# Three loads of the input moved from SyncE's DMA queue to ScalarE's, at the start of an eight-core encoder block

## What was changed

The three input loads leave SyncE's instruction stream and its queue, and become the first three instructions of ScalarE, on ScalarE's own queue. Their data, places, sizes and semaphores stay. SyncE goes on to slab 1 right behind the small vectors.

```diff
@@ block.sync @@
                 sp.dma_start(place(key), slabs[i]).then_inc(loaded(key)[0], 16)
                 if i == 0:
                     sp.dma_start(vec[:], vecs).then_inc(vec_loaded, 16)
-                    for part, ks in enumerate(X_PARTS):
-                        sp.dma_start(ib[:, ks, :], x_t[:, ks, :]).then_inc(x_loaded[part], 16)
                 if i == 1:
                     sp.dma_start(pair_eye, late_halves[:, EYE:EYE + P]).then_inc(real_loaded, 16)
@@ block.scalar @@
             step = Steps(act, act_step)
             a = nc.scalar.activation
+            for part, ks in enumerate(X_PARTS):
+                act.dma_start(ib[:, ks, :], x_t[:, ks, :]).then_inc(x_loaded[part], 16)
             act.wait_ge(lam_e, 1)
             a(lam[:, 1, :], lam[:, 0, :], ACT.Exp).then_inc(lam_e, 1)
```

## What the kernel has to compute

```python
def rmsnorm(x, g):
    xf = x.astype(jnp.float32)
    y = xf * lax.rsqrt(jnp.mean(xf * xf, axis=-1, keepdims=True) + EPS) * g.astype(jnp.float32)
    return y.astype(x.dtype)

    xn = rmsnorm(h, norm_mix_g[l])                  # 512 x 1024
    proj = xn @ w_in[l] + b_in[l]                   # 1024 x 5632
    lru_x, lru_g, q, k, v, g_lru, g_attn = jnp.split(proj, IN_OFFSETS, axis=-1)
    y_lru = rglru_branch(lru_x, lru_g, ...)         # conv, gates, scan over the sequence
    y_attn = sliding_window_attention(q, k, v, sinks)
    merged = (jax.nn.sigmoid(g_lru) * (y_lru @ w_o_lru[l])
              + jax.nn.sigmoid(g_attn) * (y_attn @ w_o_attn[l]))
    h = h + merged @ w_out[l]
    h = h + peer_ffn(rmsnorm(h, norm_ffn_g[l]), ...)   # 16 experts a head gathered from u_emb, v_emb
```

## Baseline

| what | value |
|---|---|
| time, median of three runs | 371.69 us (369.6 to 372.97) |
| time of the profiled execution | 372.57 us |
| span of its slowest core (core 5) | 370.7 us |
| spans of the eight cores | 365.7 to 370.7 us |
| busy: TensorE, VectorE, GpSimd, ScalarE | 65%, 61%, 39%, 29% |
| bytes moved by the core's DMA engines | 117.20 MB, mean 316 GB/s |
| one hardware queue, one software queue | 48.46 MB and 68.49 MB |
| landing of the input pieces after their issue, least, median, most | 8.5, 11.0, 12.3 us |

### One profiled run, no edit

How to read it: one execution, slowest core, us unless ns; L and a number is a source line. 1 busy time by engine, 2 the same in 40 slices (tenths; PEclk the granted TensorE clock), 3 DMA queues, 4 the chain that set the end, 5 groups by cost and what they waited for, 6 DMA issues and landing times.

```text
span 370.7 us, 3669 instructions; the slowest of 8 cores (365.7 to 370.7 us)
## 1 busy us (share of the span) xinstructions
PE 240.4 (65%) x1246; PEld 111.1 (30%) x1246; DVE 224.8 (61%) x516; ACT 107.0 (29%) x170; POOL 144.4 (39%) x139
## 2 busy tenths in 40 slices
PE   7799999999999799942614613605507209219096
PEld 2475555565633457830101101101001001002031
DVE  2777597959899525777664068573099570460740
ACT  2723589596689313441100001100001100000000
POOL 1001000000000000687576576676476675675840
PEclk9799999999999899985975865955957857757769
DMA  7999999998999999999999999999999999999993
GB/s 164 350 322 355 369 381 327 339 305 272 281 332 324 339 338 320 324 316 330 333 313 313 331 314 337 309 325 321 323 293 324 328 335 322 312 315 321 322 339 125
DMA packets 32148, 117.20 MB, mean 316 GB/s; under 512 B 3704, under 2 KB 3962, under 8 KB 31872
## 3 DMA queue, kind: packets, MB, share of 16 engines
q0 software_dynamic: 18720, 68.49, 56.7%
q1 hardware_dynamic: 13408, 48.46, 39.6%
HBM read 115.33 MB, written 0.26 MB: 312 GB/s over the span
## 4 chain that ended last, share of the span: by engine, by line
DMA 40%; PE 30%; issue 12%; POOL 9%; ACT 4%; DVE 2%; POOLq 0%; SPq 0%; DVEq 0%; ACTq 0%
DMA ring<-v_emb,expert 11%; DMA rows_early<-v_emb,expert 10%; PE bank L1188 7%; DMA rows_in<-u_emb,expert 7%; PE bank L1210 6%; POOL rows_in L451 5%; DMA rows_in<-v_emb,expert 4%; DMA rows_rout<-u_emb,expert 3%; PE bank L1164 3%; PE bank L1326 3%; DMA ib<-x_t 3%; DMA ring<-u_emb,expert 2%; PE bank L1199 2%; PE bank L1223 2%; POOL ring L451 2%
## 5 line engine op out<-in xcount | busy, mean ns | idle before, releaser
L451 POOL DMA_INDIRECT rows_in<-u_emb,expert x21 | 21.0, 999 | 115.7 <-DVE expert L1019 106.9
L1430 PE MATMUL bank<-ring,w_sel 128*64 128x512 f32 x100 | 32.4, 775 | 46.5 <-DVE w_sel L1121 26.0
L1107 DVE CUSTOM_DVE_ANT_0 ring<-ring,x_wide 128x1024 f32<-128x1024 f32 x26 | 31.9, 1226 | 45.3 <-DMA ring<-u_emb,expert 44.6
L622 ACT ACTIVATE acts<-dots 128x8 f32<-128x8 f32 x8 | 1.7, 210 | 157.3 <-DVEq L1110 157.3
L1430 PE MATMUL bank<-rows_early,w_sel 128*64 128x512 f32 x64 | 19.9, 719 | 33.8 <-DVE w_sel L1121 28.7
L1430 PE MATMUL bank<-rows_in,w_sel 128*64 128x512 f32 x76 | 21.7, 700 | 28.8 <-DMA rows_in<-v_emb,expert 17.6
L1107 DVE CUSTOM_DVE_ANT_0 rows_in<-rows_in,x_wide 128x1024 f32<-128x1024 f32 x21 | 25.7, 1225 | 14.4 <-DMA rows_in<-u_emb,expert 14.3
L451 POOL DMA_INDIRECT ring<-u_emb,expert x26 | 24.4, 938 | 23.2 <-issue 8.7
L451 POOL DMA_INDIRECT ring<-v_emb,expert x25 | 29.2, 1166 | 9.1 <-issue 7.9
L1210 PE MATMUL bank<-ring,xg_near 128*64 128x512 f32 x128 | 29.2, 599 | 0.0
L1430 PEld LDWEIGHTS bank<-ring,w_sel 128*64 128x64 f32 x100 | 7.1, 166 | 70.9 <-DVE w_sel L1121 42.1
(11 more groups left out here) (268 smaller groups left out, 477.4 us busy)
## 6 DMA issues: line engine op xcount, KB each, us to landing
ring<-slabs SPq DMA_DIRECT2D x75, 512.0 KB, 15.8
rows_early<-slabs SPq DMA_DIRECT2D x8, 512.0 KB, 10.7
ib<-x_t SPq DMA_DIRECT2D x2, 768.0 KB, 9.8
keys<-sub_keys SPq DMA_DIRECT2D x1, 1024.0 KB, 11.0
row<-row POOLq DMA_DIRECT2D x1, 672.0 KB, 7.6
ib<-x_t SPq DMA_DIRECT2D x1, 512.0 KB, 12.3
gw<-gates_w SPq DMA_DIRECT2D x1, 512.0 KB, 17.3
rows_wide<-slabs SPq DMA_DIRECT2D x1, 512.0 KB, 7.7
```

Of the source, the lines that this page charges most:

```text
L451: pool.indirect_dma_start(rows_of(i), None, (u_emb, v_emb)[table], bass.IndirectOffsetOnAxis(expert[:, r, GROUPS * h2 + g:GROUPS * h2 + g ...
L1107: v.tensor_tensor_reduce(slot, slot, x_wide[:], 1.0, 0.0, ALU.mult, ALU.add, dots[:, batch % 2, g:g + 1]).then_inc(dot_done, 1)
L1430: last = mm(bank[OUT_BANK][OWN * h:OWN * (h + 1), :], w_sel[:, batch % 2, g, :], rows_of(i)[:, HALF * h:HALF * (h + 1)], start=(batch == 0 ...
```

## Expected

The prediction took the input's arrival, through its second piece, to bound the first 20 us, with TensorE following. It summed 371.7 + 1.1 - 0.5 to about 372.3 us, range 369.6 to 375.2.

## Measured

Slower: a run takes 1.2% more time than it did.

The changed kernel takes 376.46 us (median of six runs) beside 371.95 us for the kernel before in its six runs. The ratio is 1.0125, with a 95% interval of 1.0088 to 1.0162: slower by 1.25%, about 4.6 us. Measured once more beside later experiments, on another chip, the same change measured 1.0104 (1.0041 to 1.0167). Some executions of every kernel show a lower granted clock on some cores and take longer (404.67 us in one of these six); the ratios and the times of the experiments are of the others, and of the traces only that of the last row of the stage table is of such an execution.

The account below looks back on a forecast made before the run.

Parts of the forecast that it names:

- What bounds the stage: First 20 us: the input's arrival bounds the kernel; second piece lands at 13.15 us, one x_hi activation, then TensorE without a break.
- Even sharing by bytes: Input and slab queues share bandwidth evenly: first piece lands near 9.4 us, 0.8 us earlier; second near 14.3, 1.1 us later.
- +1.1 us: Later start of the unbroken TensorE work, as the input's second piece lands near 14.3 us instead of 13.15.
- The 0.5 us given back by a shorter pause: Shorter pause ahead of TensorE's first matmul leaves the granted clock less idle time to fall in; may return some 0.5 us.
- Passing the shift on in full: After the first stage comes a chain of dependent work, so its shift reaches the kernel's end in full.
- Slabs beside the input: Slabs starting beside the input take bytes from it, with DMA engines 84% busy at 5 to 10 us, then full.
- The other side: Shorter pause keeps the clock at full speed through the first tile, later pieces set the pace; ends near 370.5 us.

## Review

### Why the prediction was wrong

The forecast was 372.3 us with a range of 369.6 to 375.2 us, and a chance of 0.12 for slower by over 1%. The kernel took 376.46 us against 371.95, slower by 1.25%. The direction was right, but in part by luck: the forecast had a small loss from the input's second piece, and the loss came from another load.

**Main cause.** The small vectors, behind slab 0 on SyncE's queue, became the last to arrive, and not the input. In the mean of the cores they landed at 11.8 us instead of 5.7, and ScalarE's split of slab 0 began 6.2 us later. Some 3 us of this were idle time ahead of the first input block before. TensorE's first matmul on the input began 3.2 us later (14.1 us instead of 10.9), and the second tile 3.3 us later (22.4 instead of 19.1). The first gather followed 3.3 us later, and the spans are 3.5 us longer. Two runs tie this to the loss. On the old single queue, with two input pieces put ahead of slab 0 and the vectors, the vectors landed at 12.0 us and the kernel took 1.0114 times the time before. In the changed kernel with all other slabs held back until the input was in, the vectors still landed at 11.9 us and the ratio was still 1.0079, though the bias rows, which GpSimd spreads in seven loads, were then early. In both runs the chain that ended last in the first 60 us starts with the vectors on all eight cores. In the changed kernel itself it does so on six. On the other two, one of them the slowest core, it goes through the bias rows, which the change made late as well.

- **What bounds the stage.** That the second input piece ended the chain at 13.15 us and that TensorE then ran without a break was read rightly of the slowest core before. The failed step was to carry this over: the forecast followed only the moved loads and said that the slabs come earlier. It never asked what the move did to slab 0 and the vectors, which were first in the only busy queue before, and for which ScalarE waits, in order, ahead of the first input block. Their slack was 3.0 us on the core read (slab 0's activation ran from 6.20 us for 1.04 us, then ScalarE sat idle 3.03 us until the first input block at 10.27), and the delay was 6 us.
- **Even sharing by bytes.** The forecast let two queues split the bandwidth evenly and had the second piece land at 14.3 us, 1.1 us later. The queues share by packets: 299 and 306 packets in 8 us, but 1.53 and 0.66 MB. With packets of up to 6 KB the input got the larger part, and no activation that rounds the input (`x_hi`) waited for it any more. The term "+1.1 us" stood for the input's second piece; what came was 3.3 us, from the vectors. The even split would have hidden this even from someone who asked.
- **The 0.5 us given back by a shorter pause.** There was none: TensorE's pause before its first matmul on the input grew from 2.7 to 5.7 us in the mean. The mean granted clock from 10 to 25 us fell from 0.89 to 0.80. The first tile took as long as before, 8.3 us beside 8.2, though it no longer had to wait for input pieces.
- **Passing the shift on in full.** This step held in the mean of the cores: 3.3 us at the second tile, 3.3 us at the first gather, 3.5 us in the mean span. The time, which the slowest core sets, rose more, by about 4.6 us.
- **What was not seen at all: the bias rows.** GpSimd's seven dependent loads run beside all this traffic. In the changed kernel the last went out 2.2 to 2.8 us later in two measurements, and VectorE waited 0.3 to 0.9 us in the mean for it, at its first bias addition (`kv`). On the slowest core it waited 2.6 us, where it had not waited at all before. In the kernel before it had waited on five cores, 0.95 us in the mean of all eight, so this chain had no slack on those five. Delayed alone by more, 4.0 us at the last load, it cost 0.98%; together with the delay of slab 0 and the vectors, 1.01%, and not the sum. So the loss has a main chain and a second one close behind it. An estimate from the traces of the change: without VectorE's wait for the rows the `kv` addition would have begun at 52.9 us in the mean, so 2.3 us of its 3.2 us of delay come from the late start and 0.9 us from the rows. With the other slabs held back there was no such wait, and it began at 52.9 us. How much of the time the rows add to the change is not settled: that run left 0.79% of 1.25% (the two measured on different chips), but by the mean span of all cores it left 3.9 us, beside 4.2 us in the change measured on the third chip. What the rows' delay of 2.2 to 2.8 us would cost alone was not tried.
- **Slabs beside the input.** The forecast's own cause, bandwidth lost by the input to the slabs, is real but did not act here. It did once the vectors too were moved, ahead of the input on ScalarE's queue: the vectors landed at 6.4 us, the last activation that rounds the input ended at 20.1 us instead of 18.3, the second tile stayed at 22.5 us, and 0.61% was lost. One delay had been turned into the other.
- **The other side** was a full-speed first tile after a shorter pause, 370.5 us. The pause grew, so it never came to that.

### What to carry to other kernels

Moving a load to a second queue reorders all loads, not only that one: list everything the first consumer waits for, with its in-order predecessors, and forecast the last of them. A queue of small rows loses against a queue of large rows, so a short load that gates the start should not stand in a queue beside a bulk load with larger rows. Where two chains end within a microsecond or so of each other, delaying either costs and delaying both costs little more, so mending one alone may give little back. Read the chain on every core, as the slowest core can be held by another one than most.

### What the runs showed of the hardware that I had not expected

- Two busy hardware queues kept nearly equal packet counts over 8 us: 299 and 306 in the changed kernel, 339 and 336 with the vectors first on ScalarE's queue, 411 and 411 with the input in 2 KB rows, and within 5% on every core of the three. Bytes followed the size of the rows.
- A chain of dependent loads reacts strongly to traffic at its start. From issue to landing its first load, 21 KB, took 5.7 us in the mean of the cores in the kernel before, 8.1 us in the changed kernel, and 8.3 us when it was issued at 3.9 us instead of 1.3 us. Started 4.4 us late, the chain issued its last load 6.6 us late.
- Eight load issues in a row occupied ScalarE's stream for 5.3 to 8.6 us, up to 1.07 us each, where three took 1.4 us, 0.45 us each.
